# Layer 1's neighbourhood attention in key tiles of 4 rows by 32 columns, with the table Exps moved to MLP 0

### What is the reference?

```
def neighbourhood_attention(q, k, v, k_ctx, v_ctx, rel_bias):
    ...                                   # rows = 64, GRID_W = 64, kh = 8, kw = 16
    col_start = jnp.clip(qcol - kw // 2, 0, GRID_W - kw)
    col_mask = (kcol[None, :] >= col_start[:, None]) & (kcol[None, :] < col_start[:, None] + kw)
    ...
    def one_row(r):
        rs = jnp.clip(r - kh // 2, 0, rows - kh)
        kb = lax.dynamic_slice_in_dim(kg, rs, kh, axis=1)
        ...
        bias = jnp.where(col_mask[None, None], bias, NEG_INF).transpose(0, 2, 1, 3)
        s_loc = jnp.einsum('bqhd,bikhd->bhqik', qr, kb, preferred_element_type=jnp.float32) * scale + bias[None]
        s_ctx = jnp.einsum('bqhd,blhd->bhql', qr, k_ctx, preferred_element_type=jnp.float32) * scale
        s = jnp.concatenate([s_loc.reshape(B, H, GRID_W, kh * GRID_W), s_ctx], axis=-1)
        p = jax.nn.softmax(s, axis=-1).astype(v.dtype)
        ...
```

### Which lines change?

- Local keys go in tiles of 4 grid rows by 32 columns (6 tiles in each of two column halves), each against the 40 query columns that can reach that half, and only the query rows that need it. A local step has 960 (first 8 query rows) or 880 columns (last 8), four matmuls; there are 4 local steps a head in place of 6, so 9 steps a head and 18 a pair. The local score columns of a head go from 4992 to 3680, and the product with V takes as many.
- For that the latent tokens of `h` are stored in tile order by the Identity activation of the norm (the norm of "c3" in two parts), q is written back in row order through a strided PSUM output, the query operand and the PSUM output of the product are read and written in runs of 40 columns, and V's tiles are 128 or 96 tokens.
- The table is 128 x 960, `rbt` in a new layout, multiplied in four contiguous pieces a step. All 16 Exps of the tables run in MLP 0, after the ReLUs of a segment: staged load, Exp, store to `scr_t`; the attention stage loads the finished tables. GpSimd's memset of V's columns of ones moves behind the last of those stores, after its weight loads of MLP 0.
- Tasks are set by lists: in each of the 18 steps either half a q or k projection or one v task. The order inside a step (next scores, previous values, task) is kept. A second wait on the same Exp before the values is dropped.

```diff
+        top[0] = N1
+        Tst = [put("Tst%d" % i, 960) for i in range(2)]
...
+        def h_parts(name):
+
+            n = NORMS[name][2]
+            return [(0, 256), (256, n)] if name == "c3" else [(0, n)]
+
+        def h_view(name, a, tiled):
+            return halves(a, tiled) if name in ("c1", "c2", "c3") else a
...
-        LOCAL = {(0, 0): [(3, 0, 7, 0), (4, 0, 7, 512)], (0, 1): [(5, 0, 7, 0), (1, 0, 3, 512), (6, 5, 7, 768), (7, 7, 7, 960)],
-                 (0, 2): [(2, 0, 5, 0), (0, 0, 1, 384)], (1, 0): [(6, 8, 15, 0), (7, 8, 15, 512)],
-                 (1, 1): [(8, 9, 15, 0), (11, 15, 15, 448), (9, 11, 15, 512), (10, 13, 15, 832)], (1, 2): [(5, 8, 11, 0), (4, 8, 9, 256)]}
-        MK = [128] * 11 + [64]
...
+        NU, NH = 18, 9
+        LOCAL = {0: [(1, 0, 7, 0, 0), (0, 0, 3, 320, 320), (2, 0, 7, 480, 512), (3, 4, 7, 800, 832)],
+                 1: [(3, 8, 15, 0, 0), (5, 13, 15, 320, 320), (4, 9, 15, 440, 512), (2, 8, 11, 720, 792)]}
+        WIDTH = (960, 880)
+        MK = [128] * 5 + [96]
...
+        KIND = [("p", 0, 0), ("c", 0, 0), ("l", 0, 0), ("c", 0, 1), ("l", 0, 1), ("c", 1, 0), ("l", 1, 0), ("c", 1, 1), ("l", 1, 1)]
 
...
         def width1(kind, qb, n):
...
+            return WIDTH[qb] if kind == "l" else 1024
...
+        def halves(a, tiled):
+
+            if tiled:
+                return a.rearrange("p (g h r w) -> p h g r w", h=2, w=32, r=a.shape[-1] // 64 if a.shape[-1] < 256 else 4)
+            return a.rearrange("p (g r h w) -> p h g r w", h=2, w=32, r=a.shape[-1] // 64 if a.shape[-1] < 256 else 4)
+
+        def tile_at(m, hc):
+            return 512 + 256 * m + (32 * min(4, 23 - 4 * m)) * hc
+
+        def in_rows(a, lo, hi, hc):
+
+            return a.rearrange("p (r w) -> p r w", w=64)[:, lo:hi + 1, 24 * hc:24 * hc + 40]
+
+        def v_tokens(t):
+            return 128 if t < 14 else 96
...
+        DEN = ((13, 14), (17, 18), (21, 22))
+        KQ_HALF = [(0, 1), (2, 3), (5, 6), (7, 8), (10, 11), (12, 13), (15, 16)]
+        KQ_CHAIN = [(2, 3, 4, 5), (4, 5, 6, 7), (7, 8, 9, 10), (9, 10, 11, 12), (12, 13, 14, 15), (14, 15, 16, 17), (17, 18, 19, 20)]
+        V_PE, V_DVE = (4, 9, 14, 17), (5, 10, 15, 18)
+
...
+            for cc, u in ((c, s + NU), (c + 1, s)):
+                if cc < 1 or cc > 7:
+                    continue
+                for b, key in enumerate(KQ1):
+                    for kind, at in zip(("sq", "st", "ln", "ev"), KQ_CHAIN[b]):
+                        if u == at:
+                            out.append((kind, cc) + key)
+                    for half in range(2):
+                        if u == KQ_HALF[b][half]:
+                            out.append(("kq", cc) + key + (half,))
+            for cc, u in ((c, s + NU), (c + 1, s)):
...
+                for k in range(4):
+                    if u == V_PE[k]:
+                        out.append(("va", (cc - 1) // 2 + 1, ((cc - 1) % 2) * 4 + k))
+                    if u == V_DVE[k]:
+                        out.append(("ve", (cc - 1) // 2 + 1, ((cc - 1) % 2) * 4 + k))
             return out
...
-                    t = mm(kq_bank(*key)[:, 0:n], w[:, kc, col:col + 128], hT1[:, kc, cols], kc == 0, kc == 7)
+                    t = mm(halves(kq_bank(*key), False) if kind == "q" and j else kq_bank(*key)[:, 0:n], w[:, kc, col:col + 128],
+                           halves(hT1[:, kc, cols], True) if kind == "q" and j else hT1[:, kc, cols], kc == 0, kc == 7)
...
-                    t = mm(PB[7][0:n, a * 256:(a + 1) * 256], hT1[:, kc, t_ * 128:t_ * 128 + n], w[:, kc, :], kc == 0, kc == 7)
+                    at = t_ * 128 if t_ < 4 else tile_at((t_ - 4) // 2, t_ % 2)
+                    tok = hT1[:, kc, at:at + n]
+                    t = mm(PB[7][0:n, a * 256:(a + 1) * 256], tok, w[:, kc, :], kc == 0, kc == 7)
...
-                if g >= 2:
-                    eng.wait_ge(e1.sem, e1.at(g - 2))
+
...
-                    for (m, lo, hi, col) in LOCAL[qb, n]:
-                        w = (hi - lo + 1) * 64
-                        t = mm(out[0:MK[m], col:col + w], K[0:80, 512 + m * 128:512 + m * 128 + MK[m]], Q[0:80, 512 + lo * 64:512 + lo * 64 + w], True, True)
+                    for (m, lo, hi, _, at) in LOCAL[qb]:
+                        w = (hi - lo + 1) * 40
+                        t = mm(out[0:MK[m], at:at + w], K[0:80, tile_at(m, n):tile_at(m, n) + MK[m]], in_rows(Q[0:80, 512:1536], lo, hi, n), True, True)
...
-                    for k, (m, lo, hi, col) in enumerate(LOCAL[qb, n]):
-                        w = (hi - lo + 1) * 64
-                        o = (lo - qb * 8) * 64
-                        t = mm(PB[4][:, o:o + w], V[0:MK[m], 4 + m, c % 2, vs], p[0:MK[m], col:col + w], False,
-                               n == 2 and k == len(LOCAL[qb, n]) - 1)
+                    for k, (m, lo, hi, col, _) in enumerate(LOCAL[qb]):
+                        w = (hi - lo + 1) * 40
+                        t = mm(in_rows(PB[4], lo - qb * 8, hi - qb * 8, n), V[0:MK[m], 4 + 2 * m + n, c % 2, vs],
+                               p[0:MK[m], col:col + w].rearrange("p (r w) -> p r w", w=40), False, n == 1 and k == 3)
                 t.then_inc(pv1.sem, pv1.up(g))
...
-                t3 = T1[hh].rearrange("p (r q) -> p r q", r=16)
-                for (m, lo, hi, col) in LOCAL[qb, n]:
-                    jj, nq, mk = lo - 2 * m + 11, hi - lo + 1, MK[m]
-                    t = mul(PL[g % 4][0:mk, col:col + nq * 64].rearrange("p (r q) -> p r q", q=64),
-                            E32[le % 2][0:mk, col:col + nq * 64].rearrange("p (r q) -> p r q", q=64), t3[0:mk, jj:jj + nq, :])
+                    eng.wait_ge(t_in[h % 2].sem, t_in[h % 2].at(h))
+                for (m, lo, hi, col, _) in LOCAL[qb]:
+                    at, w, mk = n * 480 + (lo - 4 * m + 8) * 40, (hi - lo + 1) * 40, MK[m]
+                    t = mul(PL[g % 4][0:mk, col:col + w], E32[le % 2][0:mk, col:col + w], T1[hh][0:mk, at:at + w])
                 t.then_inc(pl1.sem, pl1.up(g))
...
-                    t = act(h[:, c, :], tm[(N_AT[name] * 8 + c) % 3][:, 0:n], AF.Identity, bias=MOD(layer, sh, cd)[:, c:c + 1])
+                    for lo, hi in h_parts(name):
+                        t = act(h_view(name, h[:, c, lo:hi], True), h_view(name, tm[(N_AT[name] * 8 + c) % 3][:, lo:hi], False), AF.Identity,
+                                bias=MOD(layer, sh, cd)[:, c:c + 1])
                     t.then_inc(n_ha.sem, n_ha.up(name, c))
...
+            def table(h):
+                eng.wait_ge(t_in[h % 2].sem, t_in[h % 2].at("s", h))
+                act(Tst[h % 2], Tst[h % 2], AF.Exp).then_inc(t_exp.sem, t_exp.up(h))
...
                             act(mtmp[layer][i % 2][:, 0:n], PB[i % 4][:, 0:n], AF.Relu).then_inc(relu.sem, relu.up(layer, i))
+                        if layer == 0 and g and si < 3 and (g - 1) * 3 + si < 16:
+                            table((g - 1) * 3 + si)
                         if g == 0 and si == 0:
...
@@ -2187,10 +2226,6 @@
                 eng.wait_ge(l_ln.sem, l_ln.at(*key))
                 act(rs, rs, AF.Exp, scale=-0.5).then_inc(l_rs.sem, l_rs.up(*key))
 
-            def table(h):
-                eng.wait_ge(t_in[h % 2].sem, t_in[h % 2].at(h))
-                act(T1[h % 2], T1[h % 2], AF.Exp).then_inc(t_exp.sem, t_exp.up(h))
...
-            table(0)
...
-                src = psum[:, (g % 2) * 1024:(g % 2) * 1024 + width1(kind, qb, n)]
+                src = psum[:, (g % 2) * 1024:(g % 2) * 1024 + 1024]
...
-                    dst = E32[le % 2][:, 0:width1(kind, qb, n)]
+                    src = src.rearrange("p (b t) -> p b t", b=2)[:, :, 0:WIDTH[qb] // 2]
+                    dst = E32[le % 2][:, 0:WIDTH[qb]].rearrange("p (b t) -> p b t", b=2)
...
-                if i == 7 and 2 * c + hh < 15:
-                    table(2 * c + hh + 1)
-                if g % 22 in (16, 19):
-                    den(c, 0 if g % 22 == 16 else 1)
-                if g % 22 == 4 and c:
-                    den(c - 1, 2)
-            den(7, 2)
+                for j in range(3):
+                    if g >= DEN[j][0] and (g - DEN[j][0]) % NU == 0 and g - DEN[j][0] < 8 * NU:
+                        den((g - DEN[j][0]) // NU, j)
+            for j in range(3):
+                if 7 * NU + DEN[j][0] >= 8 * NU:
+                    den(7, j)
...
-            eng.wait_ge(out_mm.sem, out_mm.at(3, 7))
+            mlp(0, 1, 8)
+            eng.wait_ge(ts_out.sem, ts_out.at(15))
             for v in Vb:
                 t = eng.memset(v[:, :, :, 64:128], 1.0)
             t.then_inc(l_set.sem, l_set.up("v"))
-            mlp(0, 1, 8)
...
+            def stage(h):
+                eng.dma_start(out=Tst[h % 2], in_=d_rbt[h]).then_inc(t_in[h % 2].sem, t_in[h % 2].up("s", h))
+
+            eng.wait_ge(out_mm.sem, out_mm.at(0, 7))
+            for h in range(2):
+                stage(h)
+            for h in range(16):
+                eng.wait_ge(t_exp.sem, t_exp.at(h))
```

(121 more changed lines are left out.)

3 lines of the change are left out of this document (1 added, 2 removed).

### Where does the old version spend its time?

The page is one execution under the profiler, slowest core; times in us unless marked ns, Lnnn a source line. Parts: engine busy times, 40 slices in busy tenths (PEclk is TensorE's granted clock), DMA queues, the critical chain, the costliest instruction groups (busy, mean ns, idle before and its releaser), DMA issues.

```text
span 2072.3 us, 31702 instructions; the slowest of 8 cores (2063.6 to 2072.3 us)
## 1 busy us (share of the span) xinstructions
PE 1892.3 (91%) x9748; PEld 861.6 (42%) x9748; DVE 1195.1 (58%) x1838; ACT 1078.1 (52%) x1457; POOL 363.7 (18%) x341
## 2 busy tenths in 40 slices
PE   1898969999999999999999986888998899999998
PEld 1333423444444444444444433444444334444443
DVE  1455554535343147666666685577777647566557
ACT  3445458999999956111111134688888736211120
POOL 2312154525243122000000033010100011000000
PEclk9898979999999999999999997999999879999999
DMA  9841041267567592122222253131332523222323
GB/s 190 153 78 26 7 99 57 76 104 134 103 124 130 92 219 41 21 41 42 41 41 41 41 133 83 37 64 42 63 62 58 111 73 62 41 41 41 59 44 122
DMA packets 112366, 157.31 MB, mean 76 GB/s; under 512 B 16455, under 2 KB 73159, under 8 KB 110670
## 3 DMA queue, kind: packets, MB, share of 16 engines
q0 software_dynamic: 72224, 82.38, 27.6%
q1 hardware_dynamic: 39982, 72.91, 11.8%
HBM read 220.19 MB, written 17.45 MB: 115 GB/s over the span
## 4 chain that ended last, share of the span: by engine, by line
PE 77%; ACT 6%; DVE 6%; issue 5%; DMA 3%; another core or an unknown queue 1%; POOL 1%; DVEq 0%; ACTq 0%; SPq 0%; POOLq 0%
PE psum L697 77%; DMA x_b<-xall 2%; DVE x L1415 2%; ACT h_mlp L1894 1%; ACT E L1893 1%; ACT PT L1893 1%; DVE PL L1418 1%; DVE tmp_m L1415 1%; DVE KTL L1415 1%; ACT rs_h L1894 1%; POOL sq L2264 0%; ACT rden L1893 0%; ACT sstat L1893 0%; DVE ssk L1493 0%
## 5 line engine op out<-in xcount | busy, mean ns | idle before, releaser
L697 PE MATMUL psum<-h_mlp,w 128*128 128x512 bf16 (+1 forms) x2240 | 503.2, 380 | 9.7 <-ACT relu L1893 8.6
L1893 ACT ACTIVATE PT<-psum 128x1024 bf16<-128x1024 f32 (+1 forms) x440 | 415.5, 987 | 41.8 <-PE psum L697 30.9
L1893 ACT ACTIVATE relu<-psum 128x512 f32<-128x512 f32 (+1 forms) x224 | 131.5, 589 | 514.3 <-PE psum L697 500.3
L697 PE MATMUL psum<-act,w 128*128 128x512 bf16 (+1 forms) x1792 | 384.1, 376 | 7.8 <-DVE xT L1415 7.8
L697 PEld LDWEIGHTS psum<-h_mlp,w 128*128 128x128 bf16 x2240 | 219.3, 99 | 266.7 <-issue 25.6
L1418 DVE TENSOR_TENSOR act<-relu 128x512 bf16<-128x512 f32 (+1 forms) x224 | 152.3, 683 | 222.1 <-ACT relu L1893 222.1
L697 PE MATMUL psum<-QT,KT 96*128 96x512 bf16 (+2 forms) x896 | 255.4, 367 | 10.1 <-POOL QT L2264 4.1
L697 PEld LDWEIGHTS psum<-act,w 128*128 128x128 bf16 x1792 | 175.2, 98 | 213.9 <-issue 10.2
L697 PE MATMUL psum<-PT,Vh 128*128 128x512 bf16 (+2 forms) x896 | 255.6, 367 | 1.1 <-ACT PT L1893 0.6
L1415 DVE SCALAR_TENSOR_TENSOR xT<-psum,mods,xT 128x512 f32<-128x512 f32 (+1 forms) x288 | 207.8, 732 | 31.5 <-PE psum L697 9.3
L1415 DVE SCALAR_TENSOR_TENSOR x<-psum,mods,x 128x512 f32<-128x512 f32 x216 | 159.3, 749 | 34.2 <-PE psum L697 14.9
(11 more groups left out here) (180 smaller groups left out, 2067.7 us busy)
## 6 DMA issues: line engine op xcount, KB each, us to landing
w<-w_mlp POOLq DMA_DIRECT2D x32, 1024.0 KB, 13.6
w<-w_ada POOLq DMA_DIRECT2D x24, 1024.0 KB, 12.7
x_b<-xall POOLq DMA_DIRECT2D x9, 1024.0 KB, 15.8
T<-rbt SPq DMA_DIRECT2D x16, 512.0 KB, 4.1
RA<-scr_k SPq DMA_DIRECT2D x40, 192.0 KB, 3.4
xT<-xall SPq DMA_DIRECT2D x3, 2048.0 KB, 24.1
x<-scr_x SPq DMA_DIRECT2D x3, 2048.0 KB, 27.1
RB<-scr_k SPq DMA_DIRECT2D x40, 128.0 KB, 3.7
```

Of the source, the lines that this page charges most:

```text
L697: return eng.matmul(out, lhsT=lhsT, rhs=rhs, start=start, stop=stop)
L1893: return eng.activation(out=out, in_=in_, func=func, scale=scale)
```

### How long did it take before?

| | before |
|---|---|
| time, median of 3 runs (us) | 2075.05 (2074.42 to 2077.23) |
| profiled execution: own time / span (us) | 2074.07 / 2072.3 |
| busy over the span: TensorE / VectorE / ScalarE / GpSimd (us) | 1892.3 / 1195.1 / 1078.1 / 363.7 |
| layer 1's attention, 1308 to 1676 us: TensorE / VectorE / ScalarE busy (us) | 326.96 / 267.14 / 293.41 |
| the same stage, granted clock | 0.93 |
| its last 46 us (1630 to 1676): TensorE / ScalarE busy (us), granted clock | 38.41 / 31.17, 0.60 |
| Exp of a table `T` on ScalarE in the stage | 15 of 1061 ns each |

### What happened to the run time?

The kernel now needs 0.66% more time.

The changed kernel takes 2091.14 us (median) against 2076.14 us for the kernel before beside it: a ratio of 1.0066 (95% interval 1.0049 to 1.0083), so slower, by about 14 us. It was forecast 30 us faster, with a range that ended at 2060 us.

A forecast was written before the change was run, and what follows sets the result against it. The prediction took layer 1's attention stage as bound by TensorE's columns plus the coupling of a step's chain. Sum: 17.5 + 2 + 13 - 1.5 - 1 = 30 us less, 2075 to 2045 us, range 2029 to 2060.

The forecast's parts named there:

- the term for waits: Layer 1's attention stage: of TensorE's 34.4 us of waits for local Exps and the multiplications behind them, 13 us go.
- Columns: Attention stage: 41984 fewer score and value columns on TensorE save 17.5 us, about 2 us more at the slow clock.
- ScalarE's relief: Attention stage: ScalarE loses 21 us of local Exps and 16 us of table Exps, which feeds TensorE's waits.
- The named danger: MLP 0: 16 table loads hold up ReLUs, TensorE stands 2.5 us each, 40 us, time 2085 us; slower had chance 0.04.
- The norm in two parts: Last norm before the attention stage: Identity activations in two parts, writing permuted, add 1 to 2 us on the path.
- the tables in MLP 0: MLP 0: table Exps fall on a ScalarE busy 115.47 of 300 us, with PSUM slack, charged 1 us.

### Why was the prediction wrong?

The prediction was a gain of 30 us, to 2045 us; measured was a loss of 14, to 2091. Point by point:

- **The cause of the outcome** is one order in the new task lists of the attention stage. TensorE's v task ends a step, and the first thing of the next step is a matmul that writes the same PSUM bank, so TensorE stands until VectorE has evacuated v. That wait was 0.7 us in all before and 47.2 us in 24 places after. With the v tasks alone moved to steps that have a whole step between them and that matmul, it was 0.7 us again and the time 2051.3 us: 36 us less than with the change by the ratios to the kernel before (40 by the medians), and 1.1% faster than the kernel before. The tiles, the 18 steps, the strided operands and the tables were untouched in that run, so none of them made the loss.
- **How these microseconds divide.** In the profiles the attention stage took 385 us with the change and 346 with the v tasks moved. Of these 39 us, 30 are waits (69.8 and 39.8 us). The other 9 are TensorE's own work taking longer; this fits the granted clock, 0.90 over the 385 us and 0.92 over the 346. Time at the lower of the two levels (1.2 and 2.4 GHz) is twice what is missing to 1, so 77 and 55 us, and half of the 22 us between them is lost: 11 us by this estimate, which the rounding of the clock makes good to about 4 us.
- **The step that failed** is the term for waits: TensorE waited 34.4 us for local Exps and multiplications, and 13 us of that were to go, with the remark that each of the 18 steps has a task beside it. Instead all its waits rose by 29.4 us (40.4 to 69.8). The prediction took the waits of the kernel before as the ones that could occur, and asked by how much they would shrink; they did shrink, from 34.4 us to 1.0. It did not ask which pairs of tasks share a bank, or how far apart the new lists put them. The diff had that: v in 4, 9, 14, 17, the sum of squares in 5, 10, 15, 18, and both write bank 7. Even with the v tasks moved, the waits were 39.8 us: those for local Exps and multiplications fell from 34.4 to 4.6 us, while those for Exps of context steps rose from 1.2 to 16.6 and those for q and k evacuations from 1.0 to 13.9. So in that kernel too nothing was left of the 13 us.
- **Columns** were sized well. 17.5 us, and 2 us more for the slow clock at the end of the stage, were forecast. The stage's time without waits went from 328 us before (368 less 40.4) to 306 (346 less 39.8) with the v tasks moved: 21 us. With the change as it was it went to 315 (385 less 69.8), the 9 us above being the difference.
- **ScalarE's relief** was counted among what feeds the waits. Its load in the stage fell by 35 us, 16 of them the table Exps. Those bought nothing: with the v tasks moved and the table Exps put back into the stage, the ratio was 0.9888 where it was 0.9892, and TensorE's waits for ScalarE did not change. What the fewer local Exps alone were worth, no run shows.
- **The named danger**, tables that hold up the ReLUs in MLP 0 for a time of 2085 us, did not come. TensorE was busy 294.69 of 300 us in MLP 0 (700 to 1000 us) before and after. That the time ended at 2091 us is no support for it.
- **The norm in two parts** was put at 1 to 2 us, the tables in MLP 0 at 1 us; the first Exp of the attention stage started at 1309.3 us for 1308.4, so all that stands ahead of the stage cost about 0.9 us together.

Two partial cures show what kind of wait this was. With VectorE told to evacuate v ahead of everything else in its step, the named wait fell from 47.2 to 31.0 us, waits for the evacuations of q and k rose from 7.7 to 18.7, and the ratio to the kernel before was 1.0053 for 1.0066, with overlapping intervals; two of its five executions, at 2079.5 and 2079.7 us, were faster, so a gain of some us is neither shown nor excluded. With the sum-of-squares matmul moved behind the next scores and values instead, 23.1 us of it stayed and the ratio was 0.9961. The Trainium skill, in "Trainium Architecture — The Big Picture", section "Inside one NeuronCore", says that each engine has its own instruction stream and that they run in parallel and synchronize only through semaphores. The trace agrees: at 1477.04 us TensorE had ended, the next scores needed nothing of the bank, and it stood 3.2 us because the matmul that needed the bank was ahead of them in its stream.

What is left open: in the kernel before, with the v task moved one step closer to the matmul on its bank, so that only half a projection of 1.0 us stood between, the time rose by 22.2 us and the waits by 22.7, but only 9.5 us stood under the v evacuation. Whether the rest is its consequence or that of the fuller steps was not separated. So that the order alone costs as much in the old tiles is not shown.

### What carries over to other kernels?

When task lists are redrawn, write down for each shared bank or buffer the order of its users and the distance in steps between the one that fills it, the one that empties it and the next that fills it; when that last distance fell from two steps to one here, VectorE's queue came into TensorE's path. A table of waits of the kernel before tells what can shrink, not what can appear. Lightening an engine off the path need not buy anything: 16 us less on ScalarE bought none here. And a cure that reorders the engine waited for should be judged by the sum of all waits: here 16.2 us went from one wait and 11.0 came back under two others.

### What did the runs show of the hardware?

- **TensorE on runs of 40 columns.** The values are written to PSUM, and the queries read, in runs of 40 columns out of rows of 64. The same width before, contiguous, and after (line, shapes, count, busy us, mean ns of one; first the kernel before):

```profile
L697 PE MATMUL psum<-PL,Vb 128*128 128x320 bf16 x16 | 5.2, 327 | 0.0
L697 PE MATMUL psum<-QTL,KTL 80*128 80x320 bf16 x16 | 5.4, 336 | 0.0
```
```profile
L727 PE MATMUL psum<-PL,Vb 128*128 128x320 bf16 x96 | 29.2, 334 | 0.6 <-DVE PL L1448 0.6
L727 PE MATMUL psum<-QTL,KTL 80*128 80x320 bf16 x96 | 29.8, 340 | 3.7 <-ACT PL L1924 3.3 <-ACT E L1924 0.4
```

  327 and 334 ns, 336 and 340 ns: next to nothing. The Trainium skill, in "PSUM — Partial Sum Buffer", section "Specifications (TRN2)", has any non-contiguous access pattern slow matmuls significantly. The measurement differs and decides for this case: fp32 output in runs of 40 is not slowed to speak of.
- **The clock after a wait.** Behind the 3.21 us wait shown above, the granted clock over the next 3.5 us was 0.52, that is the lower level of 1.2 GHz, and 1.00 on either side:

```profile
1474.00:1480.00 6.00, 3.04 (x25) 2.04 (x22) 5.56 (x11) 3.56 (x6) 0.00 (x0) 1.00 0.44 68
1480.50:1484.00 3.50, 3.50 (x12) 1.33 (x12) 1.25 (x3) 2.23 (x3) 0.00 (x0) 0.52 0.00 0
1484.00:1490.00 6.00, 6.00 (x35) 2.79 (x34) 3.41 (x9) 3.52 (x6) 0.00 (x0) 1.00 0.02 3
```

  A pair of matmuls of 512 columns took 1.03 us there, for 0.60 elsewhere. So this wait cost itself and some more of slow work behind it.
